# Loads, roundings, drains and one small operation reordered in an eight-core hybrid attention block

## The diff under test

Six things are done. At the start, weights and halves of the first tiles are loaded and rounded in another order. On GpSimd the square of the norm's factor (`squared_step`) is computed behind the scaling of the ranks. `own_keys_scale` and `own_decays_exp` move on ScalarE, `own_decays` and the drains of the own and halo projections (`kv_out`) on VectorE. In the last pair one `x_part_lo` stands behind the scan. The bias rows are loaded ahead of all four slices of the group `G_ZA`, and no longer between the second and the third.

```diff
@@ sync
 load_w(G_KR, 0)
-load_xt_halves(0)
+load_xt_first(0)
 load_w(G_KR, 2)
+load_xt_second(0)
 load_w(G_KR, 4)
 load_w(G_KR, 6)
-load_xt_halves(1)
+load_xt_first(1)
+load_xt_second(1)
...
 for kt in range(0, KT, 2):
     load_w(G_Q, kt)
-load_w(G_ZA, 0)
-load_w(G_ZA, 2)
 sp.wait_ge(line_stored, 16)
 prefix_done(sp)
...
 load_bias(0, bias_loaded)
-load_w(G_ZA, 4)
-load_w(G_ZA, 6)
+for kt in range(0, KT, 2):
+    load_w(G_ZA, kt)
@@ gpsimd
 rstd_step(3)
 rank_scale(2)
 rank_scale(3)
+squared_step(2)
+squared_step(3)
 for i in SQUARES[2:]:
     rstd_step(i)                 # no longer ends in rr = rstd * rstd
     if i >= 2:
         rank_scale(i)
...
+    squared_step(i)
@@ scalar
 split_hi(act, G_KR, range(2))
-xt_halves_hi(0)
-split_hi(act, G_KR, range(2, KT))
-xt_halves_hi(1)
+xt_first_hi(0)
+split_hi(act, G_KR, range(2, HALF))
+xt_second_hi(0)
+split_hi(act, G_KR, range(HALF, KT))
+xt_first_hi(1)
+xt_second_hi(1)
...
     if q == PAIRS - 1:
+        own_keys_scale()
         log_gate(0)
...
     if q == PAIRS - 2:
         ranks_hi(0)
-        own_keys_scale()
...
 key_decays(PAIRS - 1)
-own_decays_exp()
...
-split_hi(act, G_Q, range(KT))
+split_hi(act, G_Q, range(HALF))
+own_decays_exp()
+split_hi(act, G_Q, range(HALF, KT))
 prefix_done(act)
@@ vector (the start as on scalar)
     if q == PAIRS - 1:
+        kv_out(1)
         log_sigmoid(0)
...
     x_part_hi(2 * q)
-    x_part_lo(2 * q)
+    if q < PAIRS - 1:
+        x_part_lo(2 * q)
     log_sigmoid(q)
     decay_scan(q)
+    if q == PAIRS - 1:
+        x_part_lo(2 * q)
...
-for g, kt in PIECES[PAIRS - 1]:
+for g, kt in PIECES[PAIRS - 1][0:1]:
     split_lo(dve, g, range(kt, kt + 2))
 weighted_keys(PAIRS - 1)
-own_decays()
+for g, kt in PIECES[PAIRS - 1][1:2]:
+    split_lo(dve, g, range(kt, kt + 2))
+kv_out(2)
+kv_out(0)
...
 split_lo(dve, G_Q, range(2))
-kv_out(1)
-split_lo(dve, G_Q, range(2, HALF))
-kv_out(2)
-split_lo(dve, G_Q, range(HALF, KT))
-kv_out(0)
+own_decays()
+split_lo(dve, G_Q, range(2, KT))
 prefix_done(dve)
```

More of the change, by code:

```diff
@@ L483, in load_xt, with load_xt_first, load_xt_second @@
                     sp.dma_start(xt_raw[:, i % XTB], xt[i - 2]).then_inc(xt_loaded[i % XTB], 16)
-                def load_xt_halves(i):
+                def load_xt_first(i):
                     sp.dma_start(xt_raw[:, i, 0:HALF], xt_first[i, 0]).then_inc(half_loaded[i], 16)
+                def load_xt_second(i):
                     sp.dma_start(xt_raw[:, i, HALF:KT], xt_first[i, 1]).then_inc(xt_loaded[i], 16)
@@ L615, in rstd_step, with squared_step @@
                     pool.wait_ge(rstd_ready, squared(i))
+                def squared_step(i):
+                    cols = slice(i, i + 1)
                     if i < 2:
@@ L741, in xt_part_hi, with xt_first_hi, xt_second_hi @@
                     nc.scalar.activation(xt_split(i)[:, 0], xt_raw[:, i % XTB], ACT.Copy).then_inc(xt_hi, 1)
-                def xt_halves_hi(i):
+                def xt_first_hi(i):
                     act.wait_ge(half_loaded[i], 16)
                     nc.scalar.activation(xt_split(i)[:, 0, 0:HALF], xt_raw[:, i, 0:HALF], ACT.Copy).then_inc(half_hi, 1)
+                def xt_second_hi(i):
                     act.wait_ge(xt_loaded[i], 16)
@@ L1099, in xt_part_lo, with xt_first_lo @@
                                             ALU.subtract).then_inc(xt_lo, 1)
-                def xt_halves_lo(i):
+                def xt_first_lo(i):
                     dve.wait_ge(half_hi, i + 1)
@@ L1104, in xt_halves_lo, with xt_second_lo @@
                                             xt_split(i)[:, 0, 0:HALF].bitcast(F32), ALU.subtract).then_inc(half_lo, 1)
+                def xt_second_lo(i):
                     wait_xt_hi(dve, i)
@@ L1202, in _ @@
                 split_lo(dve, G_KR, range(2))
-                xt_halves_lo(0)
-                split_lo(dve, G_KR, range(2, KT))
-                xt_halves_lo(1)
+                xt_first_lo(0)
+                split_lo(dve, G_KR, range(2, HALF))
+                xt_second_lo(0)
+                split_lo(dve, G_KR, range(HALF, KT))
+                xt_first_lo(1)
+                xt_second_lo(1)
                 def ranks_lo(q):
```

## What the kernel has to compute

```python
def hybrid_layer(x, norm_gain, w_in, w_gate_up, b_gate, rel_bias, sinks, gla_norm_gain, w_out):
    h = rmsnorm(x, norm_gain)                       # x: 1 x 2048 x 1024, f32
    proj = h @ w_in
    q_a, k_a, v_a, z_a, q_g, k_g, v_g, z_g, r_g = jnp.split(proj, idx, axis=-1)
    # window of 128, 8 query and 2 key heads of 64, a sink and a T5 bias per head
    attn = sliding_window_attention(q_a, k_a, v_a, sinks, rel_bias)
    attn = attn * jax.nn.silu(z_a)
    gk = jax.nn.log_sigmoid((r_g @ w_gate_up + b_gate)) / GLA_GATE_NORMALIZER
    # 4 heads, key 64, value 128: state' = exp(sum gk) * state + k_to_end^T v, chunks of 64
    o = gla_chunked(q_g, k_g, v_g, gk)
    gla = rmsnorm(o, gla_norm_gain).reshape(B, S, GLA_WIDTH) * jax.nn.silu(z_g)
    y = jnp.concatenate([attn, gla], axis=-1) @ w_out
    return x + y                                    # then a last rmsnorm
```

## The kernel as it stood

| what | value |
|---|---|
| time, median of 3 runs | 232.36 us (232.33 to 232.66) |
| the profiled execution, its own time | 230.79 us |
| span of its slowest core, by the profile | 228.2 us (224.6 to 228.2 us) |
| TensorE busy | 212.0 us (93%) |
| VectorE busy | 164.6 us (72%) |
| ScalarE busy | 145.5 us (64%) |
| GpSimd busy | 65.5 us (29%) |
| chain that ended last | PE 79%, DVE 6%, DMA 5%, issue 4%, ACT 3% |

### Its profile

The page is one execution under the profiler, slowest core; times in us unless marked ns, Lnnn a source line. Parts: engine busy times, 40 slices in busy tenths (PEclk is TensorE's granted clock), DMA queues, the critical chain, the costliest instruction groups (busy, mean ns, idle before and its releaser), DMA issues.

```text
span 228.1 us, 4899 instructions; the slowest of 8 cores (224.6 to 228.2 us)
## 1 busy us (share of the span) xinstructions
PE 212.0 (93%) x1452; PEld 192.3 (84%) x1452; DVE 164.6 (72%) x291; ACT 145.5 (64%) x297; POOL 65.5 (29%) x103
## 2 busy tenths in 40 slices
PE   3699998999999999999899879999999999999990
PEld 3589998999999999979799679989867867888890
DVE  5665884899969799764987493499896757846532
ACT  2668573797958698736715583449659994873421
POOL 4002715075765359540000000500020235250110
PEclk9999999999999999999999979999999999999997
DMA  4999999549799443500053569453632503564022
GB/s 79 281 324 329 346 328 316 172 142 269 231 240 307 124 149 105 187 0 3 0 171 96 164 149 174 171 182 107 179 103 83 180 6 91 165 224 170 0 92 92
DMA packets 13161, 37.24 MB, mean 163 GB/s; under 512 B 1352, under 2 KB 4304, under 8 KB 13136
## 3 DMA queue, kind: packets, MB, share of 16 engines
q1 hardware_dynamic: 12992, 36.74, 52.4%
q10 hardware_dynamic: 144, 0.20, 0.2%
HBM read 35.87 MB, written 1.06 MB: 162 GB/s over the span
## 4 chain that ended last, share of the span: by engine, by line
PE 79%; DVE 6%; DMA 5%; issue 4%; ACT 3%; SPq 1%; POOLq 0%; POOL 0%; DVEq 0%; ACTq 0%
PE acc L1610 21%; PE acc L1540 15%; PE m_bank L1589 14%; PE m_bank L1540 5%; PE acc L1720 5%; DMA w_raw<-w_kr 3%; PE m_bank L1654 2%; DMA w_raw<-w_groups 2%; PE m_bank L1637 2%; DVE w_slot L465 2%; PE m_bank L1737 2%; PE sfx L1756 2%; PE sfx L1574 2%; PE sfx L1785 1%; PE acc L1785 1%
## 5 line engine op out<-in xcount | busy, mean ns | idle before, releaser
L1610 PE MATMUL acc<-w_slot,xt_own 128*128 128x512 f32 x192 | 47.7, 398 | 0.0
L1589 PE MATMUL m_bank<-kw_s,x_s 128*128 128x256 f32 x336 | 44.0, 285 | 1.3 <-DVE kw_s L1184 1.3
L1589 PEld LDWEIGHTS m_bank<-kw_s,x_s 128*128 128x128 f32 x336 | 41.5, 191 | 1.8 <-issue 1.6
L1610 PEld LDWEIGHTS acc<-w_slot,xt_own 128*128 128x128 f32 x192 | 35.0, 188 | 8.0 <-issue 0.8
L465 DVE SCALAR_TENSOR_TENSOR w_slot<-w_raw,const,w_slot 128x512 fp32r<-128x512 f32 x48 | 34.8, 770 | 9.5 <-ACT w_slot L455 9.4
L455 ACT ACTIVATE w_slot<-w_raw,const 128x512 fp32r<-128x512 f32 x46 | 30.3, 716 | 14.0 <-DMA w_raw<-w_groups 14.0
L1540 PE MATMUL acc<-wkr,xt_s 128*128 128x272 f32 x240 | 32.3, 290 | 0.0
L1540 PEld LDWEIGHTS acc<-wkr,xt_s 128*128 128x128 f32 x240 | 30.6, 188 | 0.2
L1098 DVE TENSOR_TENSOR xt_s<-xt_raw,xt_s 128x1024 fp32r<-128x1024 f32 x13 | 15.8, 1218 | 3.4 <-ACT xt_s L741 3.1
L1118 DVE TENSOR_TENSOR x_s<-x_raw,x_s 128x1024 fp32r<-128x1024 f32 x14 | 17.2, 1226 | 0.8
L610 POOL TENSOR_SCALAR ms<-ss 128x1 f32<-128x1 f32 x16 | 4.6, 290 | 43.5 <-ACT junk L759 43.1
(11 more groups left out here) (197 smaller groups left out, 366.4 us busy)
## 6 DMA issues: line engine op xcount, KB each, us to landing
w_raw<-w_groups SPq DMA_DIRECT2D x28, 512.0 KB, 4.1
xt_raw<-xt SPq DMA_DIRECT2D x14, 512.0 KB, 8.9
x_raw<-x SPq DMA_DIRECT2D x14, 512.0 KB, 5.4
xt_raw<-xt_first SPq DMA_DIRECT2D x4, 256.0 KB, 6.2
x_own<-x SPq DMA_DIRECT2D x2, 512.0 KB, 7.9
bias<-bias_lines SPq DMA_DIRECT2D x1, 1024.0 KB, 12.0
y_flat<-x SPq DMA_DIRECT2D x1, 1024.0 KB, 8.9
out<-probs_t SPq DMA_DIRECT2D x2, 320.0 KB, 2.3
```

The source lines that it names most:

```text
L1589: last = nc.tensor.matmul(m_bank[kt // 2][:, kt % 2 * GKW:kt % 2 * GKW + GKW], x_s[:, s, a, kt * P:(kt + 1) * P], kw_s[:, w, s, :], start= ...
L1610: last = nc.tensor.matmul(acc[b][:, :], src, w_home(g)[:, w, kt, :], start=(kt == 0 and n == 0), stop=(kt == KT - 1 and n == 2))
```

## Forecast, written ahead of the run

TensorE, busy 93% of the span, was taken as the bound. About 4 us of waits would return, but a 3.3 us later second half swallows all except the scores' 0.8 us: 2.5 us more, 234.9 us, range 230.8 to 237.0.

## Timing with the edit

Change in run time: +2.1%.

| | before | changed |
|---|---|---|
| time, median | 232.35 us (231.51 to 232.66, 4 runs) | 237.36 us (235.91 to 238.13, 4 runs) |
| ratio, 95% interval | | 1.0214 [1.0158, 1.027] |
| profiled execution, then the span of its slowest core | 230.79 us, 228.2 us (core 7) | 238.13 us, 235.6 us (core 5) |
| TensorE busy, one core | 212.0 us (93%, core 4) | 214.2 us (91%, core 5) |
| ScalarE's waits for weight slices, one core | 14.0 us (core 4; 15.1 us on core 7) | 22.7 us (core 5) |

The change costs 5.0 us: its four runs took 236 to 238 us, where 234.9 us had been forecast. Runs in which the cores of a die showed a granted clock near 0.92, some 10 us longer, are left out of all ratios. Measured once more, beside one of the experiments, the same kernel took 234.75 us against 230.94 us, a ratio of 1.018 [1.0129, 1.023].

The account below looks back on a forecast made before the run.

Parts of the forecast that it names:

- That the change makes it slower, by this wait: Second half of the queries: the bias delays za's first slice, its rounding and v0's drain; 2.5 us more, slower at 0.77.
- The length of the wait: Before the second half of the queries: slice lands near 139.5 us, start about 142.4 us, 3.3 us later than before.
- The 4 us of waits that were forecast to come back: TensorE's waits at the ranks, halo's keys, first scores and last pair: about 4 us returned; only the scores' 0.8 us survives.
- 1.2 us before the ranks: Before the first pair's ranks: 1.2 us returned, as the square now stands behind GpSimd's path.
- 1.2 us before the halo's keys: TensorE's wait for the halo's keys: 1.2 us returned, as they are drained many microseconds sooner.
- 0.8 us in the last pair of tiles: Last pair: about 0.8 us returned by an earlier exponential and scan.
- Nothing at the start: Start of the kernel: no gain, since the third tile's transfer arrives as before and bounds it.
- 0.8 us at the first scores: TensorE's wait at the first scores: 0.8 us returned, the only gain that comes back behind the stall.

## Review

### Why the prediction was right in direction and too small

The forecast was 234.9 us, 2.5 us more than before; the change cost 5.0 us.

**The main cause.** The bias rows (1 MB), asked for ahead of za's weights, hold za's first slice back to 142.6 us on the slowest core. ScalarE has to round that slice before it drains the bank of v0 (144.6 to 145.3 us, before 134.8 to 135.4 us), and TensorE stands for 7.1 us there, for 3.7 to 7.1 us on the eight cores, before the second half of the queries. With the bias put back and the rest of the change kept, that wait was gone and the ratio to the kernel before was 1.0029 [0.9996, 1.0062] instead of 1.0214. With the late slice kept but rounded behind the drain, on ScalarE and VectorE, it was 1.0063 [1.0038, 1.0087]. (These two were measured together on one chip, the 1.0214 at another time; each is against the kernel before, run beside it.) So what costs is a rounding that waits for a late transfer and stands ahead of the drain, not the transfers as such.

**That the change makes it slower, by this wait: right.** The chain was forecast link by link: bias first, slice behind it, rounding, drain, queries. Each link is in the trace.

**The length of the wait: too short, and this is the first mis-sized term.** The forecast had the bias asked for at 126.5 us, the slice landed near 139.5 us and the second half started at 142.4 us, 3.3 us later than before. On the slowest core the three were 127.8, 142.6 and 145.5 us. The bias was asked for 1.3 us later: VectorE makes the lower parts of the values' last slice only at 119.5 us, behind the weighted keys, so the queries' second slice is asked for at 121.0 us and rounded at 125.0 us, and the bias waits for the loads behind it. And the slice took 12.1 us from its issue (130.4 us) instead of the 9.76 us that the forecast took over from a slice issued 3.9 us behind the bias. It was now issued 2.6 us behind it, which is 1.3 us of the difference; the other 1.1 us is a longer transfer of the two together (14.8 us from the bias's issue to the slice's landing instead of 13.6 us), and why it was longer stays open. The start moved by 6.4 us. The fastest core, with its slice at 138.6 us, started at 141.5 us: the forecast sat at the early end of the eight cores, and the slowest core sets the time.

**The clock behind the wait: the term that was left out.** The sum had no price for what a standing TensorE does next. The second half took 7.3 to 8.7 us instead of 6.0 us, at a granted clock of 0.50 (1.2 GHz) for most of its first 3 us. With 40 transposes of the identity, whose result nobody reads, put inside the wait the clock stayed at 1.00 and the half took 5.98 us on nearly all cores. The Trainium skill, "TensorE: Matmul & The Clock Gate", section "What's actually happening", says that "the default state is throttled, and activity releases the throttle"; the traces agree, at 0.50 behind 3.7 to 7.1 us of standing still and 1.00 where it was kept busy. The price could have been read from the kernel before. On two of its cores, which stood 2.4 and 2.5 us for the halo's keys, the 96 products of the queries took 13.26 and 12.66 us, where the other six took 11.76 us; on core 1 the granted clock was 0.51 in their first 3 us. Its timeline:

```profile
132.65 0.63 PE L1642 MATMUL sfx<-ident,k_s 128*128 128x128 f32 x4 [2.40 <-DVE va L1135]
...
133.26 13.26 PE L1720 MATMUL acc<-xt_own,w_slot 128*128 128x256 f32 x96
```

On the slowest core the sum is then: the start of the second half +6.4 us, its longer run +1.8 us (7.68 less 5.88), the wait of 0.8 us at the scores gone and 0.2 us less beside it. That is 7.2 us at the second scores (152.4 to 159.6 us) and 7.4 us at the end. (The profiled run of the changed kernel was its slowest, and that of the kernel before, at 230.79 us, was faster than all four timed ones; the medians differ by 5.0 us.)

**The 4 us of waits that were forecast to come back, and to be swallowed by the stall: even without the stall they do not come back in time.** With the bias put back, nothing was gained (1.0029). Point by point:

- *1.2 us before the ranks, where the square stood in GpSimd's way.* Not returned reliably. The wait comes and goes: it was on two of eight cores before, on four with only the bias moved, on five in the first trace of the changed kernel and on none in its second. GpSimd's small operations stretch when VectorE subtracts beside them. In the kernel before the square took 1.23 us, exactly over a subtraction of VectorE, and the two scalings behind it 2.17 us; in the changed kernel the two scalings take 3.26 us and two squares behind them 0.34 us. First the kernel before (core 7), then the changed one (core 5), both timelines:

```profile
25.06 1.23 DVE L1098 TENSOR_TENSOR xt_s<-xt_raw,xt_s 128x1024 fp32r<-128x1024 f32 x1 [0.50 <-ACT xt_s L741]
25.11 1.23 POOL L618 TENSOR_TENSOR rr<-rstd 128x1 f32<-128x1 f32 x1
```

```profile
25.80 3.26 POOL L634 TENSOR_SCALAR r_s<-kx,rstd 128x48 f32<-128x48 f32 x2 [0.24 <-POOL rstd L615]
...
27.57 1.23 DVE L1136 TENSOR_TENSOR x_s<-x_raw,x_s 128x1024 fp32r<-128x1024 f32 x1
29.03 0.34 POOL L624 TENSOR_TENSOR rr<-rstd 128x1 f32<-128x1 f32 x2
```

  With the square moved, the next operation waits in its place. The Trainium skill, "SBUF — State Buffer", section "SBUF: two separate sides", says of the port pair that GpSimd and VectorE share that whichever starts first, an operation of GpSimd that reads SBUF or one of VectorE with two operands from SBUF, holds it for the whole instruction, and "the other fully blocks". The rows agree with it: the square's end at 26.34 us falls on the end of VectorE's subtraction at 26.29 us, and the scalings end behind the one that ends at 28.80 us.
- *1.2 us before the halo's keys.* Returned: the wait (0.9 to 2.5 us) is on no core of the changed kernel, and the queries begin at 131.8 to 132.4 us instead of 131.4 to 134.0 us. On the slowest cores of the two kernels that is 0.85 us sooner (132.41 instead of 133.26 us), the sum of all that was gained ahead of the queries.
- *0.8 us in the last pair of tiles.* About half: the first of two waits of 0.7 us for the weighted keys is gone and the one for the scan is 0.1 us shorter, but 0.4 us for `ls`, the log of the gate's sigmoid, is new there.
- *Nothing at the start.* Right: the waits for the first weights and tiles are 2.0 us before and 2.4 us after (medians of eight cores).
- *0.8 us at the first scores.* It goes in the changed kernel only because TensorE comes so late. It was on two of eight cores before. Where the stall was taken away by putting the bias back, it was 0.7 to 2.9 us on five, in a trace of that kernel's slowest run, since VectorE came to the scores no sooner (151.8 us), held by za's third slice behind the bias.

**What stays open.** The bias alone cost 0.95% and the rest 0.3%, together 1.2%, all on one chip, and the whole change 2.1% and 1.8%, measured at other times. Likely the parts hurt each other: when the halo's keys are drained early, TensorE reaches the late drain sooner and stands there in one long piece. The second half of the queries waits for that drain in both kernels, so the longer stand should cost by the clock alone: the half took 5.98 to 5.99 us on the five cores where it can be told apart with the bias alone moved, and 7.3 to 8.7 us in the changed kernel. The parts and the whole were not measured on one chip and their intervals overlap, so this is not shown. How much time the clock alone costs is not settled either; the traces give 1.3 to 2.7 us per core, the kernel with the transposes was 0.5% faster with overlapping intervals.

### What to carry to other kernels

Before a transfer is asked for sooner, look at which load now stands behind it, and which engine has that load's first use ahead of something unrelated that others wait for: the price here was not the bandwidth but a drain queued behind a late rounding. Move the use together with the load. A wait that is read off one core's list is worth its length only if the next engine in line is really earlier; here, where the waits for the halo's keys (0.9 to 2.5 us) were gone and the bias was put back, up to 2.9 us came back at the scores. Price a long stand of TensorE at more than its length: here 3.7 to 7.1 us of it cost 1.3 to 2.7 us more. And read the waits on all cores: what stands in the list of the slowest one can be missing on most others.

### What the runs showed of the hardware

- A weight slice of 512 KB took 4.3 us from issue to landing as the median of the 28 on core 7 of the kernel before. The one issued 3.9 us behind the 1 MB of bias lines took 9.8 us there, and 7.5 to 9.8 us on the eight cores; issued 2.2 to 3.0 us behind them, in the changed kernel, it took 9.3 to 12.1 us. In these stretches the transfers of this one queue landed in the order of their issue.
- After a stand of 3.7 to 7.1 us TensorE worked at 1.2 GHz on all sixteen cores of two traces, and the next 48 products of the queries took 7.3 to 8.7 us instead of 6.0 us. On two of the sixteen, with stands of 3.7 and 4.5 us, it came back at 2.4 GHz and fell within 1.5 us, while it worked (0.79 and 0.68 in that stretch, then 0.50). Stands of 2.4 and 2.5 us did the same to two cores of the kernel before. With 1.3 to 1.9 us of standing still behind 4.5 us of transposes the 48 products took 5.98 us.
- An operation of GpSimd on 128 x 48 elements took 0.4 us at the least and up to 2 us beside VectorE's subtractions of 128 x 1024. Two in a row took from 0.8 to 3.4 us on different cores.
